# One decoder layer on eight cores: the first attention keys are made inside stage 1's last steps, the barrier between them goes, and four orders in the tail are changed

## The diff under test

In stage 1, five of the twelve first chunks of keys and values (`first_keys`) are projected between the last steps of chunk 15, with their copies (`take_keys` on ScalarE, `take_values` on VectorE) between the same steps. For this the keys `KB` and values `VV` move to the place of stage 1's weights, and the attention output, `w_o` and the tables move to where `KB` and `VV` were. Those chunks use two banks for keys and two for values; chunk 15 is projected last instead of first. The block boundary goes: every engine runs stages 1, 2 and 3 as one program, and explicit waits take its place. In the mixing loop the normed tile has three buffers instead of two and is turned four tiles behind instead of three; the last three turns stand after the first and the second step of the dense network, whose first step waits for 14 mixed tiles and 4 turned ones. VectorE copies the first two turned tiles of the gate loop before the last tile of the down projection instead of after it. In the gate loop ScalarE narrows tile i + 2 after the square of the embedding, not before. w_down is kept in eleven pieces instead of one, since its place is split.

```diff
@@ -372,11 +372,21 @@
                         turn_kc(c - 1)
                     elif pos == 11:
                         turn_ret(c - 1)
+        e.wait_ge(a_ukv, 1)
         turn_qk(NCH - 1)
+        freed(NCH - 1, 11)
+        freed(NCH - 1, 13)
+        first_keys(e, 0)
         scores(NCH - 1)
         turn_ck(NCH - 1)
+        freed(NCH - 1, 12)
+        freed(NCH - 1, 14)
+        first_keys(e, 1)
         outputs_y(NCH - 1)
+        first_keys(e, 2)
         turn_kc(NCH - 1)
+        first_keys(e, 3)
+        first_keys(e, 4)
         turn_ret(NCH - 1)
...
+        take_keys(e, 0)
         put_ck(NCH - 1)
+        take_keys(e, 1)
+        take_keys(e, 2)
         put_kc(NCH - 1)
+        take_keys(e, 3)
+        take_keys(e, 4)
         put_ret(NCH - 1)
...
+        take_values(e, 0)
+        take_values(e, 1)
         group_stats(NCH - 1)
...
+        take_values(e, 2)
         group_out(NCH - 1)
...
-    with nc.Block() as stage1:
-        stage1.sync(sp_stage1)
-        stage1.tensor(pe_stage1)
-        stage1.scalar(act_stage1)
-        stage1.vector(dve_stage1)
-        stage1.gpsimd(pool_stage1)
...
-    mlaT = at_bf(m_ph12, 4 * 2048)
+    mlaT = at_bf(o_xs + 2048, 4 * 2048)
     mla3 = mlaT.rearrange("p (k t) -> p k t", k=4)
-    w_o_sb = at_bf(m_ph12 + 4096, 8 * 1024)
+    w_o_sb = at_bf(o_xs + 6144, 8 * 1024)
     w_o3 = w_o_sb.rearrange("p (k n) -> p k n", k=8)
-    MSK = at_bf(m_ph12 + 8192, 512).rearrange("p (s q) -> p s q", s=4)
-    CS = at_f32(m_ph12 + 8448, 2048)
+    MSK = at_bf(m_ph12 + 10240, 512).rearrange("p (s q) -> p s q", s=4)
+    CS = at_f32(o_xs + 10240, 2048)
     PR = [at_bf(o_xt0 + 1024 + i * 512, 1024) for i in range(4)]
-    NUM = [at_f32(o_xt0 + 3072, 512), at_f32(m_ph12 + 4096 + 3072, 512)]
-    DEN = [at_f32(o_xt0 + 3584, 512), at_f32(m_ph12 + 4096 + 3584, 512)]
-    KB = at_bf(o_xs + 2048, S)
-    VV = at_bf(o_xs + 6144, NBLK * 192).rearrange("p (b d) -> p b d", b=NBLK)
+    NUM = [at_f32(o_xt0 + 3072, 512), at_f32(o_xs + 9216, 512)]
+    DEN = [at_f32(o_xt0 + 3584, 512), at_f32(o_xs + 9728, 512)]
+    KB = at_bf(m_ph12, S)
+    VV = at_bf(m_ph12 + 4096, NBLK * 192).rearrange("p (b d) -> p b d", b=NBLK)
...
-    PRE = list(range(15, 3, -1))
+    PRE = list(range(14, 3, -1)) + [15]
...
     def pool_stage2(e):
+        e.wait_ge(v_kr, NCH)
+        e.wait_ge(v_R, NCH)
+        e.wait_ge(v_sel, NCH)
+        e.wait_ge(p_o, 15 * NCH)
...
+    def first_keys(e, j):
+        if j >= 2:
+            e.wait_ge(a_k0, j - 1)
+            e.wait_ge(v_v0, j - 1)
+        project(e, "K", 0, PRE[j], banks[j % 2]).then_inc(p_k0, 1)
+        project(e, "V", 0, PRE[j], banks[2 + j % 2]).then_inc(p_v0, 1)
     def pe_stage2(e):
-        e.wait_ge(a_ukv, 1)
-        for j, k in enumerate(PRE):
-            if j >= 3:
-                e.wait_ge(a_k0, j - 2)
-                e.wait_ge(v_v0, j - 2)
-            project(e, "K", 0, k, banks[j % 3]).then_inc(p_k0, 1)
-            project(e, "V", 0, k, banks[3 + j % 3]).then_inc(p_v0, 1)
-            if j == 5:
+        for j in range(5, 12):
+            first_keys(e, j)
+            if j == 7:
+                e.wait_ge(v_sel, NCH)
                 e.wait_ge(g_pad, 1)
...
             if j == 9:
+                e.wait_ge(a_kc, NCH)
...
+    def take_keys(e, j):
+        c = slice(PRE[j] * 512, (PRE[j] + 1) * 512)
+        e.wait_ge(p_k0, j + 1)
+        e.copy(out=KA[0:64, c], in_=banks[j % 2][0:64, :])
+        e.copy(out=KB[64:128, c], in_=banks[j % 2][64:128, :]).then_inc(a_k0, 1)
     def act_stage2(e):
-        for j, k in enumerate(PRE):
-            e.wait_ge(p_k0, j + 1)
-            e.copy(out=KA[0:64, k * 512:(k + 1) * 512], in_=banks[j % 3][0:64, :])
-            e.copy(out=KB[64:128, k * 512:(k + 1) * 512], in_=banks[j % 3][64:128, :]).then_inc(a_k0, 1)
+        for j in range(5, 12):
+            take_keys(e, j)
         for t in range(NST):
...
+    def take_values(e, j):
+        e.wait_ge(p_v0, j + 1)
+        put_values(e, 0, PRE[j], banks[2 + j % 2]).then_inc(v_v0, 1)
...
-        for j, k in enumerate(PRE):
-            e.wait_ge(p_v0, j + 1)
-            put_values(0, k, banks[3 + j % 3]).then_inc(v_v0, 1)
-            if j == 5:
+        for j in range(3, 12):
+            take_values(e, j)
+            if j == 7:
...
-    HN = [at_bf(o_pr + 2048 + i * 512, 1024) for i in range(2)]
+    HN = [at_bf(o_pr + 2048, 1024), at_bf(o_pr + 2560, 1024), at_bf(HN2, 1024)]
...
-            if i >= 7:
-                turned(i - 3)
-        for i in range(NOWN - 3, NOWN):
+            if i >= 8:
+                turned(i - 4)
+        for i in range(NOWN - 4, NOWN):
...
-                ins = e.transpose(out=tb[:, kc * 128:(kc + 1) * 128], in_=HN[i % 2][:, kc * 128:(kc + 1) * 128], identity=ident)
+                ins = e.transpose(out=tb[:, kc * 128:(kc + 1) * 128], in_=HN[i % 3][:, kc * 128:(kc + 1) * 128], identity=ident)
...
-            if i >= 3:
-                turn_h(i - 3)
-        for i in range(NOWN - 3, NOWN):
-            turn_h(i)
+            if i >= 4:
+                turn_h(i - 4)
+        turn_h(NOWN - 4)
...
-                e.wait_ge(v_mx, NOWN)
-                e.wait_ge(v_hT, NOWN)
+                e.wait_ge(v_mx, NOWN - 2)
+                e.wait_ge(v_hT, 4)
             else:
                 e.wait_ge(d_hq, 16 * q)
             for fc in range(NFC):
                 n = q * NFC + fc
+                if n == 1:
+                    e.wait_ge(v_mx, NOWN)
                 if n >= 2:
                     e.wait_ge(v_act, n - 1)
                 f = slice(fc * 128, (fc + 1) * 128)
                 for kc in range(8):
-                    e.matmul(banks[2 * (fc % 2)], lhsT=wg3[:, kc, f], rhs=hnq[:, :, kc, :], start=(kc == 0), stop=(kc == 7))
+                    e.matmul(banks[2 * ((fc + 1) % 2)], lhsT=wg3[:, kc, f], rhs=hnq[:, :, kc, :], start=(kc == 0), stop=(kc == 7))
                 for kc in range(8):
-                    ins = e.matmul(banks[2 * (fc % 2) + 1], lhsT=WU[kc][:, f], rhs=hnq[:, :, kc, :], start=(kc == 0), stop=(kc == 7))
+                    ins = e.matmul(banks[2 * ((fc + 1) % 2) + 1], lhsT=WU[kc][:, f], rhs=hnq[:, :, kc, :], start=(kc == 0), stop=(kc == 7))
                 ins.then_inc(p_gu, 1)
+                if n == 0:
+                    turn_h(NOWN - 3)
+                elif n == 1:
+                    turn_h(NOWN - 2)
+                    turn_h(NOWN - 1)
...
         def norm_h(j):
             e.wait_ge(v_rh, j // 2 + 1)
-            if j >= 2:
-                e.wait_ge(p_hT, j - 1)
-            e.activation(out=HN[j % 2], in_=HX[j % 4], func=AF.Copy, scale=st_h(j)[:, 3:4]).then_inc(a_hn, 1)
+            if j >= 3:
+                e.wait_ge(p_hT, j - 2)
+            e.activation(out=HN[j % 3], in_=HX[j % 4], func=AF.Copy, scale=st_h(j)[:, 3:4]).then_inc(a_hn, 1)
...
-            if i + 2 < NOWN:
-                narrow(i + 2)
             e.wait_ge(p_e, i + 1)
             if i == 0:
                 ca.settle()
@@ -1454,6 +1488,8 @@
             if i >= 4:
                 e.wait_ge(v_en, i - 3)
             e.activation(out=junk, in_=pairs[1], func=AF.Square, accum_out=st_e(i)[:, 0:1]).then_inc(a_re, 1)
+            if i + 2 < NOWN:
+                narrow(i + 2)
...
-            if i >= 3:
-                turned_h(i - 3)
+            if i >= 4:
+                turned_h(i - 4)
             e.wait_ge(d_x3[i % 4], 16 * (i // 4 + 1))
             e.wait_ge(v_mx, i + 1)
             e.tensor_tensor(out=HX[i % 4], in0=HX[i % 4], in1=TM[i % 2], op=ALU.add).then_inc(v_h, 1)
             if i >= 1:
                 norm_h(i - 1)
+        norm_h(NOWN - 1)
+        turned_h(NOWN - 4)
         turned_h(NOWN - 3)
-        norm_h(NOWN - 1)
         turned_h(NOWN - 2)
         turned_h(NOWN - 1)
...
+        def turned(i):
+            e.wait_ge(p_h2T, i + 1)
+            if i >= 2:
+                e.wait_ge(p_gt, i - 1)
+            e.tensor_copy(out=H2T[i % 2].rearrange("p k t -> p (k t)"), in_=banks[i % 2].bitcast(BF16)).then_inc(v_h2T, 1)
...
+                if n == NOWN - 1:
+                    turned(0)
+                    turned(1)
                 e.wait_ge(a_rd, n + 1)
...
-        def turned(i):
-            e.wait_ge(p_h2T, i + 1)
-            if i >= 2:
-                e.wait_ge(p_gt, i - 1)
-            e.tensor_copy(out=H2T[i % 2].rearrange("p k t -> p (k t)"), in_=banks[i % 2].bitcast(BF16)).then_inc(v_h2T, 1)
-        turned(0)
-        turned(1)
         e.wait_ge(d_m4, 32)
...
     def sp_rest(e):
+        sp_stage1(e)
         sp_stage2(e)
         sp_stage3(e)
 
     def pe_rest(e):
+        pe_stage1(e)
         pe_stage2(e)
         pe_stage3(e)
...
```

(44 more changed lines are left out.)

## The computation

```python
def layer(x, p):                      # x (2, 8192, 1024), p (2, 8192, 256), float32
    xn = rmsnorm(x)
    proj = xn @ w_in                  # 1024 -> 2720: rq rk rv rg (4 heads of 128), cq 384, ckv 256, kr 32
    ret = silu(rg) * groupnorm(retention_chunkwise(rope(rq), rope(rk), rv))
    q = rmsnorm(cq) @ w_uq            # 8 heads of 96, the last 32 with rope
    k, v = split(rmsnorm(ckv) @ w_ukv)   # 8 heads: 64 keys + rope(kr) shared, 64 values
    mla = causal_softmax_attention(q, k, v)
    h = x + rmsnorm(concat(ret, mla) @ w_o)
    hn = rmsnorm(h)
    h = h + rmsnorm((silu(hn @ w_gate) * (hn @ w_up)) @ w_down)    # 2816 wide
    return h + rmsnorm(p @ w_ple_proj) * sigmoid(h @ w_ple_gate + b)
```

## Where the time went without the edit

| what | value |
|---|---|
| median of 3 runs | 1806.03 us (1800.25 to 1807.2) |
| the profiled execution | 1807.63 us, its span on the slowest core 1805.8 us |
| spans of the 8 cores | 1791.7 to 1805.8 us |
| mean granted PE clock, per core | 0.974 to 0.985 of full speed |
| busy share: PE, ACT, DVE, POOL | 92%, 54%, 51%, 19% |

### Its profile

The page is one execution under the profiler, slowest core; times in us unless marked ns, Lnnn a source line. Parts: engine busy times, 40 slices in busy tenths (PEclk is TensorE's granted clock), DMA queues, the critical chain, the costliest instruction groups (busy, mean ns, idle before and its releaser), DMA issues.

```text
span 1805.8 us, 29771 instructions; the slowest of 8 cores (1791.7 to 1805.8 us)
## 1 busy us (share of the span) xinstructions
PE 1659.2 (92%) x9280; PEld 798.8 (44%) x9280; DVE 916.2 (51%) x1767; ACT 975.7 (54%) x1466; POOL 351.6 (19%) x457
## 2 busy tenths in 40 slices
PE   3899999999779999999999999969999999999897
PEld 1455555555444444445344433434444444444332
DVE  2676777767656556648548324861111111111365
ACT  4544445444468898898898998742111121212343
POOL 2455555555460000000000100001020110201111
PEclk9999999999989999999999999979999999999999
DMA  9754554544120000000000574769020110205443
GB/s 281 191 112 113 117 117 108 119 111 110 26 36 1 1 1 1 1 1 1 1 1 1 87 119 66 248 215 154 24 93 1 70 47 24 93 1 119 139 163 117
DMA packets 39798, 145.85 MB, mean 81 GB/s; under 512 B 4192, under 2 KB 4576, under 8 KB 36448
## 3 DMA queue, kind: packets, MB, share of 16 engines
q1 hardware_dynamic: 28800, 102.99, 17.1%
q0 software_dynamic: 10848, 40.97, 14.3%
HBM read 156.59 MB, written 28.31 MB: 102 GB/s over the span
## 4 chain that ended last, share of the span: by engine, by line
PE 51%; ACT 9%; DVE 4%; issue 4%; DMA 2%; ACTq 0%; POOL 0%; SPq 0%; DVEq 0%; POOLq 0%
PE ps L1354 9%; PE ps L1356 9%; PE ps L1373 8%; PE ps L1025 8%; ACT arena L1051 8%; PE ps L1010 5%; PE ps L1012 5%; PE ps L1386 2%; PE ps L953 1%; PE ps L957 1%; DMA arena<-hs 1%; PE ps L962 1%; PE ps L1315 1%; DVE arena L1120 1%; PE ps L1337 1%
## 5 line engine op out<-in xcount | busy, mean ns | idle before, releaser
L1051 ACT ACTIVATE arena<-ps 128x1024 bf16<-128x1024 f32 (+1 forms) x576 | 532.9, 974 | 73.2 <-PE ps L1010 40.1
L284 PE MATMUL ps<-arena 128*128 128x512 bf16 (+2 forms) x1920 | 387.8, 354 | 33.4 <-ACT arena L416 29.5
L1025 PE MATMUL ps<-arena 128*128 128x512 bf16 (+3 forms) x1280 | 332.9, 349 | 13.0 <-DVE arena L1133 12.8
L284 PEld LDWEIGHTS ps<-arena 128*128 128x128 bf16 x1920 | 182.2, 98 | 189.5 <-issue 42.7
L1512 DVE TENSOR_TENSOR arena<-arena,ps 128x512 bf16<-128x512 f32 x88 | 60.6, 688 | 245.1 <-ACT arena L1435 245.1
L1435 ACT ACTIVATE arena<-ps 128x512 f32<-128x512 f32 x88 | 52.6, 597 | 237.5 <-PE ps L1356 237.5
L1025 PEld LDWEIGHTS ps<-arena 128*128 128x128 bf16 x1280 | 117.0, 97 | 139.6 <-issue 32.9
L1010 PE MATMUL ps<-arena 96*128 96x512 bf16 (+3 forms) x640 | 166.8, 350 | 9.0 <-ACT arena L1051 4.0
L1354 PE MATMUL ps<-arena 128*128 128x512 bf16 x704 | 169.1, 381 | 1.8 <-DVE arena L1482 1.8
L1012 PE MATMUL ps<-arena 128*128 128x512 bf16 (+3 forms) x640 | 164.0, 345 | 6.2 <-ACT arena L1051 3.9
L1356 PE MATMUL ps<-arena 128*128 128x512 bf16 x704 | 168.3, 380 | 0.0
(11 more groups left out here) (201 smaller groups left out, 2136.7 us busy)
## 6 DMA issues: line engine op xcount, KB each, us to landing
arena<-x_all SPq DMA_DIRECT2D x80, 512.0 KB, 4.0
arena<-xt_all POOLq DMA_DIRECT2D x16, 1024.0 KB, 9.6
hs<-arena SPq DMA_DIRECT2D x32, 512.0 KB, 2.7
arena<-hs SPq DMA_DIRECT2D x32, 512.0 KB, 4.0
arena<-w_in SPq DMA_DIRECT2D x8, 1024.0 KB, 15.2
out<-arena SPq DMA_DIRECT2D x16, 512.0 KB, 2.9
arena<-w_gate POOLq DMA_DIRECT2D x8, 704.0 KB, 25.2
arena<-w_up POOLq DMA_DIRECT2D x8, 704.0 KB, 31.3
```

The lines of the kernel that those rows point to most:

```text
L284: ins = e.matmul(pbank(c, pos)[:, 0:ncol], lhsT=XT[c % 2][:, kc, slot * 128:(slot + 1) * 128], rhs=w_in3[:, kc, c0:c0 + ncol], start=(kc = ...
L1025: ins = e.matmul(ACC[run(t) % 2][:, 512 - w:512], lhsT=VV[:, blk, 64 * a:64 * a + 128], rhs=pr[:, j, :], start=(first(t) and j == 0), stop ...
L1051: e.activation(out=prob_view(t), in_=score_view(t), func=AF.Exp).then_inc(a_ex, 1)
```

## Expected

The prediction took PE, busy 92% of the span, as the bound, with unchanged work and fewer waits. Its terms, 4 + 7 + 2 + 5 + 9 = 27 us, gave 1780 us, range 1768 to 1795 us.

## Measured

The kernel now needs 1.3% less time.

The changed kernel takes 1781.68 us (median of 5 runs, four of them 1780.27 to 1782.03 us), the kernel before 1806.03 us (1800.25 to 1808.4 us). The ratio is 0.9869, with a 95% interval of 0.9849 to 0.9889: 24 us or 1.3% faster.

What follows compares the result with a forecast made beforehand.

Steps and rivals of the forecast that it cites:

- four joints: Places where PE waits, from stage 1 to the gate loop; terms of 4, 7, 2, 5 and 9 us, sum 27 us.
- First keys inside stage 1's tail: Stage 1 to attention: sixth chunk follows the last turn sooner, less copies, POOL table wait and table load; net 4 us.
- Last turns behind the first dense steps: Mixing to dense network: PE's waits and low-clock matmuls go, third step then waits some 3 us for DVE; net 7 us.
- Waits for the norm inside the mixing loop: The other 11.6 us of turn waits: only 2 us counted back, since DVE is busy 80% there.
- the whole joint: Mixing to dense network: 7 us for turns behind dense steps, 2 us from the other turn waits.
- Early copies of the first two turned tiles: Gate loop: the early copies remove the 4.2 us wait and a low-clock stretch, 5 us.
- Narrowing behind the square: Gate loop: square no longer stands behind a narrowing waiting for a load; most of the 10.7 us wait goes, 9 us.
- the case for no gain: Gate-loop waits become sigmoid waits, low clock at joints; some 6 us remain, 1800 us; chance of within 0.5% 0.08.

## Looking back

### Why the prediction was right

**The main cause.** PE did the same work with fewer waits at its joints, and about 19 of the 24 us come from orders in stage 3, not from the first keys. With all of stage 3 in its old order and the rest of the change kept, the kernel took 1800 us, where the kernel before took 1803 us on the same chip; with everything it takes 1781.7 us. The two large parts are the joint from the mixing loop to the dense network (8.5 us came back when only this joint was put back) and the place of ScalarE's narrowing in the gate loop (9.2 us came back when only that was undone).

**The total.** The forecast was 1780 us, as a sum of 27 us over four joints; the kernel takes 1781.7 us, 24.4 us less than before. The terms, each by what its own experiment gave back, are 3.4, 5.6, 3.9, 1.3 and 9.2 us, 23.4 us together. Most mechanisms were right, but two terms were missed by a factor of two or more, in opposite directions, and that the total came within 2 us is in part luck.

**First keys inside stage 1's tail: 4 us forecast, 3.4 us measured** at the first exponential (median core; 2.0 us on the slowest; 1.8 to 3.6 us over the seven traces of kernels with this stage 1). The sixth chunk came 8.2 us earlier; PE then waited 2.5 us for the table that POOL makes, as forecast, and the table load of 1.28 us stood in front of the exponential, as forecast. Two things were not in the forecast: behind the wait and at the first scores PE ran at the low clock (0.67 and 0.50 granted), and the added copies, for which 1 us of delay was counted, did not move the last turn of stage 1 (499.36 instead of 499.23 us). In the kernel before, the load stood at the first copy behind the boundary, and PE did not wait for it. The Trainium skill, "ScalarE: Activation LUTs", section "What ACT_TABLE_LOAD costs", gives about 1283 ns for a load, and 2.66 us with the drain that it counts to it. The trace agrees with the first figure, 1.28 us, but not with the second: the exponential starts 1.29 us after the load does. What carries this term is the interleaving: with the five chunks behind the last turn and still no boundary, the first exponential came 6.2 us later than in the changed kernel, and 2.8 us later than with the boundary. Taking away the boundary shortened PE's way from the last turn to the next projection from 1.7 to 0.4 us, but that went again into projections that share two banks instead of three, and the load and the low clock at the first scores cost 1.7 us.

**Last turns behind the first dense steps: 7 us forecast, 5.6 us measured** by putting the turns back in front. The third dense step waits 3.9 us for VectorE, where some 3 us were forecast.

**Waits for the norm inside the mixing loop: 2 us forecast, 3.9 us measured; this term was too small.** The step that failed was to count only 2 of 11.6 us of waits back because VectorE is busy 80% of the loop. With the turns three tiles behind again PE waited 11.8 us for ScalarE's norm on one core, the loop took 70.7 us instead of 63.2 us, and 3.9 us were lost up to the down projection. A share of 80% leaves room, and the changed loop uses it: VectorE is busy 88% of it, where it was 82% before. The waits came from PE's order, which had the turn of a tile stand before the next mixing products, so each late norm also held up the mixing that feeds the other engines: ScalarE waited 17.7 us for mixing products before, 16.3 us with the turns three behind again, and 5.9 us in the changed kernel. VectorE's wait for the stores of turned tiles fell with it, from 7.9 to 2.9 us, and its part in the 3.9 us is not known. For the whole joint 9 us were forecast and 8.5 us came back. The medians of all cores before and after differ by 12.7 us, but about 3 us of that is not the change: in the trace of the kernel before, cores 0 to 3 were granted a clock of 0.91 from 1220 to 1250 us and took 3 us longer in the dense network than cores 4 to 7. Some 1.4 us stay without a cause.

**Early copies of the first two turned tiles: 5 us forecast, 1.3 us measured; this step failed.** The wait of 4.2 us ahead of the first gate matmul did vanish. But PE had only come sooner to its next need: behind the first tile's gate products it ran into a wait of 3.6 us for the first normed embedding, whose small steps on POOL stood behind POOL's last addition of 2.35 us. With the copies late again, the way to the gate loop was 4.3 us longer and the gate matmuls 3.0 us shorter. The forecast priced the wait that goes and did not follow PE to the next one.

**Narrowing behind the square: 9 us forecast, 9.2 us measured** when it alone was undone, and 7.8 us between the kernel before and the one with only the copies late (100.0 to 92.2 us of gate matmuls). The size was in part luck. It was read on the slowest core, whose gate matmuls took 107.9 us while the median core's took 100.0 us; over the eight cores the waits were 7.3 to 10.7 us. The term held all the same, since the matmuls behind a wait can cost too: four that take 1.02 us took 1.86 us behind a wait of 2.7 us. The waits for the load did not turn into waits for the sigmoid, which was the case for no gain: ScalarE still waits 10.1 us for loads, but PE does not wait for the sigmoid.

### What to carry to other kernels

- When a wait of the critical engine is removed, follow that engine to the next thing it needs and ask whether that is ready any sooner; a wait whose successor is late by itself is only moved. Here 4.3 us became 1.3 us.
- An engine that is busy 80% of a loop need not bound it. Before discounting waits for it, ask whether the waiting engine's own order starves the others; one more tile of distance between a product and the step that turns it gave 3.9 us.
- In a helper engine's order, put what the critical engine waits for ahead of work that can be held up by a load. Moving one such line was worth 9.2 us, more than twice what the whole change to stage 1 brought (3.4 us).
- Before calling a difference between two traces the change's, compare the cores within each trace. Four cores with a granted clock of 0.91 for 30 us made one stretch look 3 us more improved than it was.

### What the runs showed of the hardware

- A wait can cost more than its length: behind the 4.2 us wait with the copies late, the first eight gate matmuls took 3.57 us at the low clock of 1.2 GHz (0.50 granted), against 1.89 us at 2.4 GHz (1.00 granted) in the changed kernel, where PE came to them straight from the down projection.
- In both kernels without the block boundary, with the chunks interleaved or behind the last turn, ScalarE's table load stands between scores and exponential, on the path (519.60 and 523.42 us); with the boundary it stood at the first copy behind it, beside the path (502.04 us). Its 1.28 us are the same. Right behind a busy ScalarE it costs no more: in the changed kernel a load at 1204.92 us follows an activation that ends at 1204.90 us, and the next activation starts at 1206.22 us.
